# Feed-forward gate and up products by Strassen's scheme: seven block products in place of eight

### Which function is being tuned?

```python
def _swiglu(xn, w_gate, w_up, w_down):
    return (jax.nn.silu(xn @ w_gate) * (xn @ w_up)) @ w_down

h = h + _swiglu(_rms(h, p["g_norm_ffn"]), p["w_ffn_gate"], p["w_ffn_up"], p["w_ffn_down"])
```

### What does the change do?

The gate and up matrices of a group (1024 x 256) are seen as 2 x 2 blocks of 512 x 128, the activations (1024 x 640) as 2 x 2 blocks of 512 x 320. The four output blocks come from seven block products with sums of blocks (the Winograd form) instead of eight without. Each block product is 4 tiles of 128 rows with three matmuls of 320 columns each, so a group has 84 matmuls for 96. Each is added up in one PSUM bank, twelve in a row, and three of the seven are added onto a bank that holds an earlier product, after VectorE or ScalarE has read it.

The sums of activation blocks (`T1` to `T4`) are made once by VectorE, while the `ox` slots run, and split there. The sums of weight blocks (`sum1`, `sum2`, `sum4`, and one in place) are made by VectorE for every group, 128x512 each. High parts of the weight blocks are made by ScalarE, low parts of blocks 0, 2, 4, 5, 6 by GpSimd and of blocks 1, 3 by VectorE; four buffers of 128x512 for each go round. VectorE puts the outputs together with seven operations on 320 columns and three on 640. Gate and up slots have loads of their own (two pairs of buffers); groups take the two halves of PSUM in turn. The loops over groups are written out in place of hardware loops. Some semaphores are merged or renamed; in stages other than `ox` and the feed-forward network nothing else changes.

```diff
-        fnh = at("fnh", A_O, [P, DT, NT], F32R)
-        fnl = at("fnl", A_O + T20, [P, DT, NT], F32R)
+        KH = DT // 2
+        XB = 4 * KH * HALF
+        B11, T1, T3, T2, T4, B21, B22 = range(7)
+        xhi = at("xhi", A_O, [P, 7, KH, HALF], F32R)
+        xlo_a = at("xlo_a", A_O + 7 * XB, [P, 5, KH, HALF], F32R)
+        xlo_b = at("xlo_b", B_O + 15360, [P, 2, KH, HALF], F32R)
+        assert A_O + 12 * XB <= V_O and B_O + 15360 + 2 * XB <= M_O + 5120
+        xdif = at("xdif", MASK_O, [P, 3, HALF])
+        sum4 = at("sum4", MASK_O, [P, KH * P])
+        u2 = at("u2", M_O + 5120, [P, HALF])
+        u4 = at("u4", M_O + 5120 + 4 * HALF, [P, HALF])
+        p1 = at("p1", MASK_O + 2 * KB, [P, HALF])
...
+        sum1 = at("sum1", o + 8 * KB, [P, KH * P])
+        sum2 = at("sum2", o + 10 * KB, [P, KH * P])
+        fwh = [at(f"fwh{s}", o + (12 + 2 * s) * KB, [P, KH, P], F32R) for s in range(4)]
+        fwl = [at(f"fwl{s}", o + (20 + 2 * s) * KB, [P, KH, P], F32R) for s in range(4)]
...
+        GROUPS = [(c, i) for c, n in enumerate(THIRDS) for i in range(n)]
+        FIRST = [sum(THIRDS[:c]) for c in range(len(THIRDS) + 1)]
...
+        def block_of(q, n):
+            one, two = fraw[pair_of_group(q)]
+            left, right = slice(0, KH * P), slice(KH * P, 2 * KH * P)
+            return (one[:, left], sum1[:], sum2[:], two[:, left], one[:, right], sum4[:], two[:, right])[n]
...
+        def high_count(q, n):
+            return 8 * q + n + (1 if n < 4 else 2)
+        def group_hi(act, q, n):
+            if 7 * q + n >= 4:
+                act.wait_ge(S["f_product"], 7 * q + n - 3)
+            if n in (0, 4, 6):
+                pair_landed(act, q)
+            else:
+                act.wait_ge(S["fw_sum"], 4 * q + {1: 1, 2: 2, 3: 3, 5: 4}[n])
+            nc.scalar.activation(fwh[(7 * q + n) % 4][:].rearrange("p a b -> p (a b)"), block_of(q, n), ACT.Copy).then_inc(S["f_act"], 1)
+        def group_lo(eng, on, q, n, done):
+            eng.wait_ge(S["f_act"], high_count(q, n))
+            r = (7 * q + n) % 4
+            on.tensor_tensor(fwl[r][:].rearrange("p a b -> p (a b)"), block_of(q, n),
+                             fwh[r][:].rearrange("p a b -> p (a b)").bitcast(F32), ALU.subtract).then_inc(done, 1)
+        def group_lo_pool(pool, q, n):
+            group_lo(pool, nc.gpsimd, q, n, S["fw_lo_pool"])
+        def group_lo_dve(dve, q, n):
+            group_lo(dve, nc.vector, q, n, S["fw_lo_dve"])
+        def group_sum(dve, q, n):
+            a11, s1, s2, a21, a12, s4, a22 = [block_of(q, x) for x in range(7)]
+            if n == 1:
+                pair_landed(dve, q)
+                if q:
+                    dve.wait_ge(S["f_act"], high_count(q - 1, 1))
+                out, x, y, op = s1, a21, a22, ALU.add
+            elif n == 2:
+                dve.wait_ge(S["fw_sum"], 4 * q + 1)
+                if q:
+                    dve.wait_ge(S["fw_lo_pool"], 5 * (q - 1) + 2)
+                out, x, y, op = s2, s1, a11, ALU.subtract
+            elif n == 3:
+                out, x, y, op = a21, a21, a11, ALU.subtract
+            else:
+                dve.wait_ge(S["fw_sum"], 4 * q + 2)
+                if q:
+                    dve.wait_ge(S["fw_lo_pool"], 5 * (q - 1) + 4)
+                out, x, y, op = s4, a12, s2, ALU.subtract
+            nc.vector.tensor_tensor(out, x, y, op).then_inc(S["fw_sum"], 1)
...
+        def banks(q):
+            t = 2 if GROUPS[q][1] % 2 == 0 else 0
+            return [cut(ps[t + b // 2], b % 2) for b in range(4)]
...
+                kk = k % KH
+                hi_part(act, 0, n0 + k + 2)
+                if k < KH:
+                    act.wait_ge(S["xn_ready"], 3 * DT + 2 * k + 2)
+                    nc.scalar.activation(xhi[:, B11:T1 + 1, kk, :], n3_bufs[3][k % 2][:].rearrange("p (a c) -> p a c", a=2), ACT.Copy)\
+                        .then_inc(S["xh_ready"], 1)
+                else:
+                    act.wait_ge(S["xn_ready"], 4 * DT + 4 * kk + 3)
+                    nc.scalar.activation(xhi[:, T3:T2 + 1, kk, :], xdif[:, 0:2, :], ACT.Copy).then_inc(S["xh_ready"], 1)
+                    nc.scalar.activation(xhi[:, B21:B22 + 1, kk, :], n3_bufs[3][k % 2][:].rearrange("p (a c) -> p a c", a=2), ACT.Copy)\
+                        .then_inc(S["xh_ready"], 1)
+                    act.wait_ge(S["xn_ready"], 4 * DT + 4 * kk + 4)
+                    nc.scalar.activation(xhi[:, T4, kk, :], xdif[:, 2, :], ACT.Copy).then_inc(S["xh_ready"], 1)
+                if k == 4:
+                    group_hi(act, 0, 0)
+                if k == 5:
+                    group_hi(act, 0, 1)
+                if k == 6:
+                    group_hi(act, 0, 2)
+                    group_hi(act, 0, 3)
...
+                    more = q + 1 < FIRST[c + 1]
+                    act.wait_ge(S["f_product"], 7 * q + 1)
+                    if q == 0:
+                        act.wait_ge(S["xdif_low"], 2 * KH)
+                    nc.scalar.activation(p1[:], banks(q)[0], ACT.Copy).then_inc(S["f_act"], 1)
+                    group_hi(act, q, 4)
+                    if q > FIRST[c]:
+                        hidden_high(q - 1)
+                    group_hi(act, q, 5)
+                    group_hi(act, q, 6)
+                    if q == 0:
+                        stats_act(act, 3, lambda k: ht[:, k, :], n3_bufs)
+                    for n in range(3 if more else 0):
+                        group_hi(act, q + 1, n)
+                    act.wait_ge(S["f_dve"], 10 * q + 6)
+                    nc.scalar.activation(fth[:], fgt[:], ACT.Tanh, scale=0.5).then_inc(S["hidden_act"], 1)
+                    if more:
+                        group_hi(act, q + 1, 3)
+                hidden_high(FIRST[c + 1] - 1)
...
+                s, kk = k % 2, k % KH
+                hk, wk = ht[:, k, :], n3_bufs[3][k % 2]
+                dve.wait_ge(S["mm_done"], n0 + k + 3)
+                nc.vector.tensor_tensor(hk, hk, span(ps[s]), ALU.add).then_inc(S["h_added"], 1)
+                dve.wait_ge(S["h_added"], DT + k + 1)
+                dve.sem_inc(psum_free[s], 1)
+                if k >= 2:
+                    dve.wait_ge(S["xl_ready"], 3 * DT + k - 1)
+                nc.vector.tensor_scalar(wk[:], hk, v1("g_norm_ffn", k), None, ALU.mult).then_inc(S["xn_ready"], 1)
+                if k < KH:
+                    dve.wait_ge(S["xn_ready"], 3 * DT + 2 * k + 1)
+                    nc.vector.tensor_tensor(wk[:, right], wk[:, right], wk[:, left], ALU.subtract).then_inc(S["xn_ready"], 1)
+                else:
+                    dve.wait_ge(S["xn_ready"], 4 * DT + 4 * kk + 1)
+                    if kk:
+                        dve.wait_ge(S["xdif_low"], 2 * kk)
+                    nc.vector.scalar_tensor_tensor(out=xdif[:, 0, :], in0=ht[:, kk, right], scalar=v1("g_norm_ffn", kk), in1=wk[:, right],
+                                                   op0=ALU.mult, op1=ALU.subtract).then_inc(S["xn_ready"], 1)
+                    dve.wait_ge(S["xn_ready"], 4 * DT + 4 * kk + 2)
+                    nc.vector.scalar_tensor_tensor(out=xdif[:, 1, :], in0=ht[:, kk, left], scalar=v1("g_norm_ffn", kk), in1=xdif[:, 0, :],
+                                                   op0=ALU.mult, op1=ALU.subtract).then_inc(S["xn_ready"], 1)
+                    dve.wait_ge(S["xn_ready"], 4 * DT + 4 * kk + 3)
+                    nc.vector.tensor_tensor(xdif[:, 2, :], wk[:, left], xdif[:, 1, :], ALU.subtract).then_inc(S["xn_ready"], 1)
+                dve.wait_ge(S["sq_part"], part + 2 * k)
+                nc.vector.tensor_tensor(sq_[:], hk, hk, ALU.mult).then_inc(S["sq_part"], 1)
+                if k >= KH:
+                    difference_low(kk, 2, T3)
+                dve.wait_ge(S["sq_part"], part + 2 * k + 1)
+                nc.vector.tensor_tensor(total[:], total[:], sq_[:], ALU.add).then_inc(S["sq_part"], 1)
+                if k >= KH:
+                    difference_low(kk, 1, T4)
+                if k == 4:
+                    group_sum(dve, 0, 1)
+                if k == 5:
+                    group_sum(dve, 0, 2)
+                    group_sum(dve, 0, 3)
+                if k == 6:
+                    group_lo_dve(dve, 0, 1)
+                    group_lo_dve(dve, 0, 3)
...
+                if q == 0:
+                    dve.wait_ge(S["xdif_low"], 2 * KH)
+                group_sum(dve, q, 5)
+                dve.wait_ge(S["f_act"], 8 * q + 5)
+                product(3)
+                done(nc.vector.tensor_tensor(u2[:], p1[:], six, ALU.add))
+                made(1)
+                done(nc.vector.tensor_tensor(u4[:], u2[:], five, ALU.add))
+                if more:
+                    group_sum(dve, q + 1, 1)
+                product(4)
+                made(2)
+                if q == 0:
+                    dve.wait_ge(S["xl_ready"], 4 * DT)
+                done(nc.vector.tensor_tensor(fut[:, right], u4[:], seven, ALU.add))
+                if more:
```

(138 more changed lines are left out.)

157 lines of the change are left out of this document (97 added, 60 removed).

### Where does the old version spend its time?

The page is one execution under the profiler, slowest core; times in us unless marked ns, Lnnn a source line. Parts: engine busy times, 40 slices in busy tenths (PEclk is TensorE's granted clock), DMA queues, the critical chain, the costliest instruction groups (busy, mean ns, idle before and its releaser), DMA issues.

```text
span 1662.5 us, 34638 instructions
## 1 busy us (share of the span) xinstructions
PE 1525.1 (92%) x14022; PEld 1419.8 (85%) x14022; DVE 847.7 (51%) x1201; ACT 477.1 (29%) x728; POOL 507.0 (30%) x312
## 2 busy tenths in 40 slices
PE   5999999998865899988999999769999999999995
PEld 5999999998524899964899999439999999999995
DVE  5499999705596766347447630327422112211247
ACT  4222222224561223412122432322333122212221
POOL 3455542034300000001454012006444334433441
PEclk9999999999866999987799999989999999999997
DMA  4212235233301110223132442362122212222222
GB/s 154 72 67 76 76 83 82 76 106 111 115 0 14 16 15 15 61 85 124 64 127 95 147 151 106 136 245 73 66 76 73 78 64 75 76 76 76 76 84 81
DMA packets 75850, 141.05 MB, mean 85 GB/s; under 512 B 43328, under 2 KB 46016, under 8 KB 73712
## 3 DMA queue, kind: packets, MB, share of 16 engines
q1 hardware_dynamic: 71760, 134.30, 25.3%
q0 software_dynamic: 1280, 5.24, 0.8%
q10 hardware_dynamic: 2720, 0.20, 0.1%
HBM read 124.76 MB, written 12.99 MB: 83 GB/s over the span
## 4 chain that ended last, share of the span: by engine, by line
PE 53%; issue 21%; DVE 11%; POOL 9%; ACT 2%; DMA 1%; POOLq 0%; SPq 0%; DVEq 0%; ACTq 0%; PEldq 0%
PE ps L395 37%; PE ps L500 11%; POOL wlo L373 7%; POOL hdl L1918 2%; PE ps L1979 1%; PE ps L2102 1%; DMA kc<-in_kc 1%; DVE ar L1675 1%; DVE wlo L343 1%; DVE acc L1514 1%; PE ps L2025 1%; DVE p_L L1620 1%; PE ps L2111 1%; ACT whi L337 0%; ACT pex L1385 0%
## 5 line engine op out<-in xcount | busy, mean ns | idle before, releaser
L373 POOL TENSOR_TENSOR wlo<-raw,whi 128x1024 fp32r<-128x1024 f32 x149 | 378.4, 2539 | 552.5 <-ACT whi L362 552.1
L362 ACT ACTIVATE whi<-raw 128x1024 fp32r<-128x1024 f32 x158 | 166.8, 1055 | 280.3 <-PE ps L395 272.7
L395 PE MATMUL ps<-fnl,whi 128*128 128x320 f32 x704 | 160.7, 309 | 0.0
L395 PE MATMUL ps<-fnh,wlo 128*128 128x320 f32 x704 | 160.4, 309 | 0.0
L395 PE MATMUL ps<-fnh,whi 128*128 128x320 f32 x704 | 160.4, 309 | 0.0
L395 PE MATMUL ps<-xnl,whi 128*128 128x320 f32 x672 | 153.7, 310 | 1.3 <-DVE wlo L373 1.3
L395 PE MATMUL ps<-xnh,wlo 128*128 128x320 f32 x672 | 153.2, 309 | 0.0
L395 PE MATMUL ps<-xnh,whi 128*128 128x320 f32 x672 | 153.1, 309 | 0.0
L395 PEld LDWEIGHTS ps<-fnl,whi 128*128 128x128 f32 x704 | 117.7, 188 | 0.3
L395 PEld LDWEIGHTS ps<-fnh,wlo 128*128 128x128 f32 x704 | 117.7, 188 | 0.0
L395 PEld LDWEIGHTS ps<-fnh,whi 128*128 128x128 f32 x704 | 117.6, 188 | 0.0
(11 more groups left out here) (337 smaller groups left out, 3258.8 us busy)
## 6 DMA issues: line engine op xcount, KB each, us to landing
raw<-in_slots SPq DMA_DIRECT2D x174, 512.0 KB, 3.3
kc<-in_kc SPq DMA_DIRECT2D x4, 2048.0 KB, 8.9
vc<-in_vc SPq DMA_DIRECT2D x8, 1024.0 KB, 8.6
xin<-in_x SPq DMA_DIRECT2D x4, 640.0 KB, 7.7
tmp_g<-tmp POOLq DMA_DIRECT2D x8, 320.0 KB, 2.5
tmp_m<-pr POOLq DMA_DIRECT2D x8, 320.0 KB, 3.4
m1t<-tmp_m SPq DMA_DIRECT2D x1, 2560.0 KB, 12.9
t2t<-tmp_g SPq DMA_DIRECT2D x1, 2560.0 KB, 18.8
```

The costliest lines, as they stand in the source:

```text
L362: nc.scalar.activation(whi[s][:].rearrange("p a b -> p (a b)"), raw[s][:], ACT.Copy).then_inc(S["w_hi"], 1)
L373: on.tensor_tensor(wlo[s][:].rearrange("p a b -> p (a b)"), raw[s][:], whi[s][:].rearrange("p a b -> p (a b)").bitcast(F32), ALU.subtract) ...
L395: last = nc.tensor.matmul(cut(ps[s], h, n), a[:, k, :], b[:, k, h * w:(h + 1) * w], start=(k == 0 and q == 0), stop=(k == k_tiles - 1 and ...
```

### What were the times without the change?

| | before |
|---|---|
| time, median | 1666.16 us |
| span of the profiled execution | 1662.5 us |
| TensorE matmul (PE) busy | 1525.1 us, 92% |
| VectorE (DVE) busy | 847.7 us, 51% |
| ScalarE (ACT) busy | 477.1 us, 29% |
| GpSimd (POOL) busy | 507.0 us, 30% |
| from 1200 to 1244 us, inside the gate and up products | PE 44.00, DVE 9.90, ACT 14.32, POOL 21.79 us busy; granted clock 1.00 |

### What did the forecast say?

From about 1172 us on the kernel was taken as bound by TensorE, at 0.1467 us a matmul. Sum: 1666.2 - 38.7 (fewer matmuls) + 3.5 (ends) = 1631 us, range 1623 to 1648 us.

### Faster or slower?

The edit cost 0.91% of the run time.

The kernel became slower. It took 1679.62 us (median of four runs, 1676.20 to 1681.55) beside 1665.58 us for the kernel before in the same measurements: a ratio of 1.0091 with a 95% interval of 1.0074 to 1.0107. Forecast were 1631 us.

A forecast was written before the change was run, and what follows sets the result against it.

The forecast's parts named there:

- Twelve of 96 matmuls less per group would save 38.7 us: Gate and up products on TensorE: 22 groups, 12 matmuls fewer each at 0.1467 us, 38.7 us less; a group takes 12.3 us.
- The work fits under 12.3 us: Added work per gate and up group fits under TensorE's 12.3 us: GpSimd 7.9 us, VectorE 9.1 us.
- Groups run without idle time: Gate and up groups: even the tightest order found leaves TensorE without idle time, at 12.3 us a group.
- the low part of block 5: Tightest chain in a group: ready about 7.8 us after the previous group's last product; TensorE wants it at 8.8 us.
- The way to slower: VectorE's block sums wait for GpSimd in turns: group about 15 us, kernel about 1690 us; slower by over 0.5%: chance 0.04.
- the weighted tile: VectorE's operation after the last ox slot, taking 2.62 us because it waits for GpSimd.
- The ends cost 3 to 4 us: Unhidden waits: some 2 us at the third block product after the ox slots, 1 to 2 at the last down product.
- A milder rival: Gate and up groups lose some tenths of a us each from many handoffs, kernel about 1640 us; no separate chance given.
- The 1 to 2 us at the last down product: End of the kernel: the last chunk's down product may wait 1 to 2 us for its last hidden tile.

### Why was the prediction wrong?

**The main cause.** The kernel took 1679.6 us where 1631 were forecast, because VectorE and GpSimd shut each other out. A VectorE operation with both operands in SBUF and a GpSimd subtraction do not run at once; the later waits for the whole of the other. A 512-column sum takes VectorE 0.69 us alone and 1.35 to 1.78 us in turns, the product `fhd` 0.82 alone and 1.80. The change put four block sums and two low parts per group on VectorE, beside GpSimd's five low parts, and the turns cost VectorE 5.0 us per group: 9.3 us of work became 14.26 us, the length of a group, where TensorE needed 12.3 and the old group took 14.08. With GpSimd's low parts in the groups cut to an eighth of their columns (the rest left out), and VectorE's work untouched, the group fell to 12.32 us and the kernel from 1679.6 to 1640.6 us. With GpSimd cut in the tiles ahead of the groups as well, and the first group prepared earlier, it fell to 1625.1 us. With all low parts of weight blocks moved to VectorE and nothing left out it took 1646.9 us.

**What the notes say of it.** In "SBUF — State Buffer", section "Who interferes with whom", the Trainium skill states that a VectorE instruction with two SBUF inputs contends with a GpSimd instruction that reads SBUF, and not with one that only writes it, and that the shared ports are an exclusive lock. This case agrees in both halves: a sum of 0.69 us took up to 2.90 beside GpSimd's subtractions, and, in the kernel with GpSimd cut ahead of the groups, the sum of squares issued at 1159.42 us, inside a GpSimd memset from 1159.06 to 1159.70, took its plain 0.82 us, and the memset the 0.64 us that it takes in the next tiles too.

**Twelve of 96 matmuls less per group would save 38.7 us.** Right. Seven eighths of the old products, with nothing added, took 1625.9 us beside 1663.9: 38.0 us, at full granted clock and with no gap.

**The work fits under 12.3 us: GpSimd 7.9, VectorE 9.1.** Right for each alone: VectorE's own work was 9.3 us, and GpSimd's is 5 x 1.30 + 1.57 = 8.1 by the rows that had no turns. The failing step was to hold each against 12.3 by itself. What both do on operands in SBUF has to be added up. VectorE spent some 6.5 of its 9.3 us on operations that can collide (six of 512 columns at about 0.6 us from start to start, one of 320 at 0.4 and three of 640 at 0.82), and GpSimd's 7.9 were to run at the same time. Added up these are 14.4 us, where 12.3 were there and 14.26 were measured; the nearness is partly luck, since GpSimd still stood idle for over 4 us of a group.

**Groups run without idle time; the low part of block 5 has 1 us of slack.** Wrong. The order of events was the right one and the tightest place was the right one: TensorE waited 1.11 us per group for just that low part and 0.33 for VectorE's first output sum; with the slower first matmuls behind each wait this makes the 1.9 us between 12.32 and 14.26. But the durations in that chain were those of engines left alone. From the end of a group's last product (1247.70 us) to the end of that low part (1258.29) it took 10.6 us, where 7.8 were forecast and 8.8 were there: VectorE, behind with its turns, came to the last product 1.7 us late (1249.42), `fhd` lost 0.98 us and GpSimd's low part 0.4.

**The way to slower, block sums that wait for GpSimd, was set aside.** This was the mechanism that came true, with the estimate of 15 us per group near the 14.26 measured. It was set aside, with 0.04 for slower, because `fhd` took 0.826 us although GpSimd was at work beside it. That row was read from one side only. At 1204.30 us `fhd` had begun before GpSimd's low part (1204.52), so GpSimd paid. The kernel before, VectorE's `fhd`, then GpSimd's two low parts of one group:

```profile
1204.30 0.83 DVE L1820 TENSOR_TENSOR fhd<-fsg,fut 128x640 f32<-128x640 f32 x1
```

```profile
1198.97 2.40 POOL L373 TENSOR_TENSOR wlo<-raw,whi 128x1024 fp32r<-128x1024 f32 x1 [4.22 <-ACT whi L362]
1204.52 2.87 POOL L373 TENSOR_TENSOR wlo<-raw,whi 128x1024 fp32r<-128x1024 f32 x1 [3.16 <-ACT whi L362]
```

The second takes 0.47 us more, about what was left of `fhd` (0.61 us). An operation of 2.40 us that takes 2.87 when another engine began just before it is the sign of turns, and the weighted tile that took 2.62 us was the same sign from the other side. That tile has one operand of 640 columns and a factor per partition; it ended 0.3 us after GpSimd's low part (1172.85 to 1175.26), and in the changed kernel, with GpSimd idle, it took 0.55 us. So the turns are not confined to operations with two tiles as operands.

**The ends cost 3 to 4 us, some 2 of them before the third block product.** Wrong by size: the start alone cost 16.6 us. (With only GpSimd's low parts in the groups cut, and the groups at 12.32 us, the first down product still came 2.5 us later than in the kernel before, where eight groups save 14.1.) TensorE stood 11.84 us after the first block product. The step that failed was to look only at the chain after the last `ox` slot and not at whether VectorE keeps up in the tiles before it. From the fifth tile on VectorE took 11.5 to 12.0 us a tile, where TensorE's slot takes 7.04, so it came late with everything. The excess was turns too: in the tile from 1163.59 us three operations hold 4.7 of its 11.65 us beyond what they take undisturbed (2.20 for 0.82, 1.58 for 0.48, 2.90 for 0.69). With GpSimd's operations cut in those tiles and the first group's preparation moved ahead, a tile took 5.75 us. Moving that preparation alone gave back 3.0 us in the trace. The granted clock, 0.50 (the 1.2 GHz level) while TensorE stood, added a little: after the stand 13 steps of 0.267 us instead of 0.147, 1.6 us.

With the turns out of the way the start cost 2 us (12.1 saved of 14.1), the size that was forecast, but by luck: the third block product, for which the 2 us were put down, waited 0.3 us. TensorE instead waited 1.83 us in the second group, because VectorE works 4.14 us on the reciprocal of the norm in between, which the forecast did not count (the changed kernel has the same wait of 1.83 us at 1205.53 us); 13 matmuls at half clock after it cost 1.6 us, and 2.1 us that the kernel before waited for its norm were gone. The 1 to 2 us at the last down product were not there either: it waited 1.1 us for its hidden tile, as in the kernel before (1.2).

**A milder rival, some tenths per group from handoffs, 1640 us.** It did not show: with the same handoffs, and GpSimd's low parts short, a group took 12.32 us.

What stays open is how the 39 us of the groups divide between VectorE's lost time and GpSimd's own lateness. No run had GpSimd's full low parts without the exclusion, and both kernels that freed the groups also shortened the chain through GpSimd to the low part of block 5. What speaks for the turns there are the rows: that chain was forecast at 7.8 us with undisturbed durations, which would have fitted. That VectorE was the limit rests on its 14.05 busy us of 14.26 beside GpSimd's 10.06, and on the run that gave it all low parts of weight blocks: 21 operations in place of 16, and 12.70 us a group.

### What carries over to other kernels?

When an engine's idle time is to take up new work, first ask which operations of VectorE read two operands from SBUF, or show longer rows beside GpSimd as the weighted tile did, and add GpSimd's time on SBUF to theirs; the sum, not each alone, has to fit. Moving low parts from GpSimd to VectorE, which looked the fuller engine, made the changed kernel 33 us faster (1646.9 us, below the 1663.9 of the kernel before). And look for a price on both sides of an overlap: the engine that came first shows its plain time, and only the other's row is long.

### What did the runs show of the hardware?

- A 512-column VectorE operation on two SBUF operands took 0.69 us alone and 1.35 to 1.78 us in turns in the group shown. GpSimd's subtraction of the same size took 1.30 us when VectorE left it alone (changed kernel, at 1195.04 us) and 1.74 in turns. When both have a queue of such operations they alternate one by one, and a pair takes 0.54 + 1.16 = 1.70 us.
- A VectorE operation of 320 columns with one operand in PSUM kept its 0.47 to 0.49 us under the same conditions; scalar_tensor_tensor on two SBUF operands does not escape (changed kernel, at 1153.15 us: 2.58 us for 0.55, issued 0.36 us after a GpSimd low part began), nor does a tensor_scalar of 640 columns (kernel before: 2.62 us; changed kernel with GpSimd idle: 0.55).
- Twelve matmuls in a row into one PSUM bank, each with a weight load of its own, cost nothing: 12.32 us for 84, the same 0.1467 us as in alternating banks.
